# The token mixer of a two-layer trunk: causal convolution shifted and summed by TensorE, score mask added in PSUM, input chunks reordered, attention and convolution heads normed in two steps

## The diff under test

- The input chunks are taken in the order q; k, v and part of gate_b; gate_c; the rest of gate_b; hc. The transposes of q and k come in the middle of the second unit of gate_c.
- The mask is put into PSUM by a bf16 product with an identity ahead of the scores, which add to it; VectorE takes the maximum, and ScalarE the exponentials, straight from PSUM.
- VectorE alone multiplies u by the three taps. TensorE sums them in PSUM: two float32 products with an identity for tap 2, and for each of the other taps three float32 products of 512 columns with shifted identities (`later`). The copies between SBUF areas are gone, and so is GpSimd's part.
- The attention heads are normed and transposed first, then the convolution heads. The output product takes the attention half of the rows of `w_out` for both output halves, then the convolution half.

Core of the diff:

```diff
-CONV_POOL = 2
...
+        taps = [tap1[:], qT[:].rearrange("p a s -> p (a s)").rearrange("p (t c) -> p t c", t=T)]
...
-        CHUNK = [(0, CH), (CH, CH), (C0, CH), (H0, CH), (2 * CH, C0 - 2 * CH)]
-        CONV_CUT = (0, CONV_POOL * HEAD, CW)
+        CHUNK = [(0, CH), (CH, CH), (C0, CH), (H0, CH)]
+        B2_AT, B2_WIDTH = 2 * CH, C0 - 2 * CH
+        B2_UNIT = 6
+        CHUNK_UNIT = (0, 2, 4, 7)
+        CHUNK_BANK = ((0, 1), (2, 3), (0, 1), (3, 2))
+        OUT_ORDER = ((0, 0), (1, 0), (0, 1), (1, 1))
...
-            eng.tensor_tensor(u2, u2, tap(0), ALU.mult)
-            link(eng.tensor_tensor(u1, u1, tap(1), ALU.mult))
-            eng.tensor_tensor(u, u, tap(2), ALU.mult)
-            link(eng.tensor_tensor(u2, u2, u1, ALU.add))
-            link(eng.tensor_tensor(u2, u2, u, ALU.add))
-            eng.tensor_tensor(xn[:, :, AW + a:AW + b], proj[:, :, B0 + a:B0 + b], u2,
-                              ALU.mult).then_inc(s_conv_done[part], 1)
...
-                for part in range(2):
-                    sp.wait_ge(s_u[part], l + 1)
-                for i, us in enumerate(u_shift):
-                    s = i + 1
-                    sp.dma_start(us[s:P, :, :], proj[0:P - s, :, C0:H0]).then_inc(s_shift, 16)
-                    sp.dma_start(us[0:s, 1, :], proj[P - s:P, 0, C0:H0]).then_inc(s_shift, 16)
+                for i, (n, h) in enumerate(OUT_ORDER):
+                    load_unit(sp, (MIX[l] + IN_UNITS + i, 0), src[:, 4 * h:4 * h + 4, n * CH:(n + 1) * CH])
...
-                pool.wait_ge(s_pjo, 4 * l + 1)
-                for i, us in enumerate(u_shift):
-                    pool.memset(us[0:i + 1, 0, :], 0.0)
-                pool.wait_ge(s_pjo, 4 * l + 4)
-                conv_input(pool, l, 0)
-                conv(pool, link, l, 0)
...
+                ahead(base + 7)
                 act.wait_ge(s_qkT, l + 1)
                 act.mul(qT[:, 0:2, :], ps[:, 4, :], HEAD ** -0.5).then_inc(s_qkA, 1)
                 act.copy(kT[:], ps[:, 6, :]).then_inc(s_qkA, 1)
+                copy_out(2)
+                ahead(base + 9)
                 act.activation(table[:], half_neg[:], ACT.Exp)
+                act.wait_ge(s_negm, T * l + 1)
+                exps(1)
+                act.wait_ge(s_negm, T * l + 2)
+                exps(0)
+                act.activation(sink_e[:], sink_d[:], ACT.Exp).then_inc(s_esink, 1)
                 ahead(base + 10)
-                act.wait_ge(s_negm, T * l + 1)
-                exps(1, range(N_Q // 2))
+                probs_out(0)
+                probs_out(2)
                 copy_out(3)
-                exps(1, range(N_Q // 2, N_Q))
-                act.wait_ge(s_negm, T * l + 2)
-                exps(0, range(N_Q))
-                act.activation(sink_e[:], sink_d[:], ACT.Exp).then_inc(s_esink, 1)
-                for g in range(0, 6, 2):
-                    act.wait_ge(s_pT, 6 * l + g + 1)
-                    act.copy(pT[:, PT_AT[g]:PT_AT[g] + 4, :], ps[:, PT_BANK[g], :]).then_inc(s_pTA, 1)
+                probs_out(4)
                 ahead(base + 12)
...
                     last.then_inc(s_hsq, 1)
-                act.wait_ge(s_conv_done[0], l + 1)
-                act.wait_ge(s_conv_done[1], l + 1)
+                turn_hi(3 * l + 1, range(2))
+                act.wait_ge(s_gated, l + 1)
                 act.activation(squared[:, :, AW:D], xn[:, :, AW:D], ACT.Square).then_inc(s_hsq, 1)
-                turn_hi(3 * l + 1, range(4))
...
-                dve.wait_ge(s_score, 3 * l + 1)
-                dve.tensor_tensor(sc[0][:, 0], ps[:, 0, :], wide(mask[:, P:2 * P], 4), ALU.add)
-                dve.tensor_tensor(sc[0][:, 1], ps[:, 1, :], wide(mask[:, P:2 * P], 4), ALU.add).then_inc(s_masked, 1)
-                for i in range(2):
-                    dve.wait_ge(s_score, 3 * l + 2 + i)
-                    dve.tensor_tensor(sc[1][:, 0, 2 * i:2 * i + 2], ps[:, 4 + i, :], wide(mask[:], 2), ALU.add)
-                    last = dve.tensor_tensor(sc[1][:, 1, 2 * i:2 * i + 2], ps[:, 6 + i, :], wide(mask[:], 2),
-                                             ALU.add)
-                link(last)
...
+                    dve.wait_ge(s_score, T * l + T - t)
+                    b = 4 * t
+                    link(dve.tensor_reduce(smax[:, t, :].rearrange("p (i x) -> p x i", x=2),
+                                           ps[:, b:b + 2 * (t + 1), :].rearrange("p b n -> p (b n)").rearrange(
...
+                dve.wait_ge(s_pjo, 4 * l + 4)
+                dve.wait_ge(s_conv, 16 * (l + 1))
+                u, hc = proj[:, :, C0:C0 + CW], proj[:, :, H0:H0 + CW]
+                link(dve.tensor_tensor(u, u, hc, ALU.mult))
+                for i, v in ((2, hc), (1, taps[0]), (0, taps[1])):
+                    dve.tensor_tensor(v, u, conv_row[:, i, :].unsqueeze(1).to_broadcast([P, T, CW]),
+                                      ALU.mult).then_inc(s_tap, 1)
+                ahead(base + 11)
+                attn, conv = slice(0, N_Q), slice(N_Q, NH)
                 dve.wait_ge(s_hsq, 3 * l + 2)
-                dve.tensor_tensor(ssq_h[:, :, 0:N_Q], ssq_h[:, :, 0:N_Q], den[:], ALU.mult)
+                link(dve.tensor_tensor(ssq_h[:, :, attn], ssq_h[:, :, attn], den[:], ALU.mult))
+                head_rsqrt(attn)
+                link(dve.tensor_tensor(rden[:], rden[:], rstd_h[:, :, attn], ALU.mult))
+                by_head(xn[:, :, 0:AW], ps[:, 4:4 + T, :], rden[:]).then_inc(s_xn, 1)
+                turn_lo(3 * l + 1, range(2))
+                dve.wait_ge(s_conv_ps, l + 1)
+                dve.wait_ge(s_last, l + 1)
+                dve.tensor_tensor(xn[:, :, AW:D], ps[:, 2:2 + T, :], proj[:, :, B0:C0], ALU.mult).then_inc(s_gated, 1)
+                ahead(base + 12)
                 dve.wait_ge(s_hsq, 3 * l + 3)
-                link(dve.tensor_reduce(ssq_h[:, :, N_Q:NH], squared[:, :, AW:D].rearrange(
+                link(dve.tensor_reduce(ssq_h[:, :, conv], squared[:, :, AW:D].rearrange(
                     "p t (h d) -> p t h d", d=HEAD), AX, ALU.add))
-                head_rsqrt()
-                link(dve.tensor_tensor(rden[:], rden[:], rstd_h[:, :, 0:N_Q], ALU.mult))
-                for src, dst, scale in ((ps[:, 0:T, :], xn[:, :, 0:AW], rden[:]),
-                                        (xn[:, :, AW:D], xn[:, :, AW:D], rstd_h[:, :, N_Q:NH])):
-                    src, dst = (a.rearrange("p t (h d) -> p t h d", d=HEAD) for a in (src, dst))
-                    dve.tensor_tensor(dst, src, scale.unsqueeze(3).to_broadcast([P, T, N_Q, HEAD]),
-                                      ALU.mult).then_inc(s_xn, 1)
-                turn_lo(3 * l + 1, range(4))
+                head_rsqrt(conv)
+                by_head(xn[:, :, AW:D], xn[:, :, AW:D], rstd_h[:, :, conv]).then_inc(s_xn, 1)
+                turn_lo(3 * l + 1, range(2, 4))
...
+                def scores(t):
+                    width = (t + 1) * P
+                    for g in range(2 * (t + 1)):
+                        pe.matmul(ps[:, 4 * t + g, :], ident_b[:],
+                                  (mask_two if t else mask_own)[:].rearrange("p a b -> p (a b)"),
+                                  start=True, stop=False, skip_group_check=True)
                     for i in range(4):
                         for x in range(2):
                             rows = slice(x * HEAD, (x + 1) * HEAD)
-                            if t == 0:
-                                o = ps[:, x, i * P:(i + 1) * P]
-                            else:
-                                o = ps[:, 4 + 2 * x + i // 2, (i % 2) * S:(i % 2 + 1) * S]
-                            mm = pe.matmul(o, qT[rows, i, t * P:(t + 1) * P], kT[rows, i // 2, 0:(t + 1) * P],
-                                           start=True, stop=True)
-                        if (t == 0 and i == 3) or (t == 1 and i % 2):
-                            mm.then_inc(s_score, 1)
-                chunk(3, 1)
-                chunk(4, 0)
-                pe.wait_ge(s_pjo, 4 * l + 4)
-                for g in range(6):
-                    t = 1 if g < 4 else 0
-                    if g % 4 == 0:
-                        pe.wait_ge(s_exp, 3 * l + 3 - t)
-                    for m in range(4):
-                        n = PT_AT[g] - N_Q * t + m
-                        h, kt = n // (t + 1), n % (t + 1)
-                        mm = pe.transpose(ps[:, PT_BANK[g], m * P:(m + 1) * P],
-                                          sc[t][:, h % 2, h // 2, kt * P:(kt + 1) * P], ident[:])
-                    mm.then_inc(s_pT, 1)
-                pe.wait_ge(s_last, l + 1)
-                for i, t in enumerate((1, 0)):
-                    pe.wait_ge(s_pTA, 3 * l + 2 + i)
-                    pe.wait_ge(s_pTD, 3 * l + 2 + i)
+                            b, m = (4 + 2 * x + i // 2, i % 2) if t else (x, i)
+                            mm = pe.matmul(ps[:, b, m * width:(m + 1) * width],
+                                           qT[rows, i, t * P:(t + 1) * P], kT[rows, i // 2, 0:width],
```

(215 more changed lines are left out.)

56 lines of the change are left out of this document (18 added, 38 removed).

## The computation

```python
proj = rms_norm(x) @ w_in                       # 1024 -> 2304: q 512, k 128, v 128, gate_b, gate_c, hc 512 each
attn = sliding_window_attention(rope(q), rope(k), v, sinks)     # window 128, 8 query heads, 2 key heads
u = gate_c * hc
conv = gate_b * (w[0] * u[t-2] + w[1] * u[t-1] + w[2] * u[t])   # causal, per channel, zeros before the first token
y = rms_norm over each head of 64 of concat(attn, conv)
x = x + y @ w_out
```

## Baseline

| | |
|---|---|
| time, median of 3 runs | 1575.49 us (1574.25 to 1576.34) |
| span of the profiled execution | 1574.1 us |
| TensorE busy | 1449.6 us (92%) |
| VectorE busy | 1160.3 us (74%) |
| ScalarE busy | 963.7 us (61%) |
| GpSimd busy | 36.5 us (2%) |
| TensorE idle just before the transposes of line 1011, waiting for VectorE's `xn` | 68.8 us in all (longest in layer 0 34.3 us, in layer 1 34.5 us) |
| DMA share and granted TensorE clock, 465 to 478 us | 0.85, 0.50 |
| granted TensorE clock, 429 to 447 us and 492 to 515 us | 1.00 and 0.91 |

### One profiled run, no edit

How to read it: one execution, slowest core, us unless ns; L and a number is a source line. 1 busy time by engine, 2 the same in 40 slices (tenths; PEclk the granted TensorE clock), 3 DMA queues, 4 the chain that set the end, 5 groups by cost and what they waited for, 6 DMA issues and landing times.

```text
span 1574.1 us, 20464 instructions
## 1 busy us (share of the span) xinstructions
PE 1449.6 (92%) x7352; PEld 1217.0 (77%) x7352; DVE 1160.3 (74%) x857; ACT 963.7 (61%) x852; POOL 36.5 (2%) x85
## 2 busy tenths in 40 slices
PE   7918999999964799999999999999999999999997
PEld 5817999997853578878878878877887887887885
DVE  5745444444646588888888888888888888888887
ACT  5614433333552477677777767767767767776775
POOL 1020000000001100000000000000000000000000
PEclk9959999999986799999999999999999999999999
DMA  9134555554513299989989979989998998998993
GB/s 337 63 116 152 184 181 182 185 185 164 177 61 126 76 336 373 350 321 357 369 298 375 373 282 364 377 301 355 370 345 325 365 365 299 369 366 296 376 365 143
DMA packets 186978, 432.95 MB, mean 275 GB/s; under 512 B 8226, under 2 KB 10322, under 8 KB 186954
## 3 DMA queue, kind: packets, MB, share of 16 engines
q1 hardware_dynamic: 184906, 429.96, 75.6%
q0 software_dynamic: 576, 2.62, 0.5%
q10 hardware_dynamic: 1472, 0.04, 0.1%
HBM read 429.46 MB, written 1.05 MB: 273 GB/s over the span
## 4 chain that ended last, share of the span: by engine, by line
PE 84%; DVE 7%; ACT 2%; SPq 2%; DMA 2%; issue 2%; DVEq 0%; POOL 0%; ACTq 0%; POOLq 0%
PE ps L985 26%; PE ps L987 26%; PE ps L986 26%; DVE lo L294 3%; SPq L342 2%; DMA u_shift<-proj 2%; PE ps L1160 2%; ACT hi L289 1%; PE ps L1237 1%; PE ps L1235 1%; DVE x_sb L971 1%; DVE smax L781 0%; DVE xT_lo L704 0%; PE ps L1009 0%; SPq L341 0%
## 5 line engine op out<-in xcount | busy, mean ns | idle before, releaser
L294 DVE TENSOR_TENSOR lo<-raw,hi 128x2048 fp32r<-128x2048 f32 x406 | 923.2, 2289 | 261.7 <-ACT hi L289 261.5
L289 ACT CAST hi<-raw 128x2048 fp32r<-128x2048 f32 x406 | 774.7, 1915 | 327.9 <-PE ps L987 325.8
L985 PE MATMUL ps<-hi,xT_hi 128*128 128x512 f32 (+1 forms) x1120 | 442.5, 395 | 16.6 <-DVE lo L294 12.2
L987 PE MATMUL ps<-hi,xT_lo 128*128 128x512 f32 (+1 forms) x1120 | 435.0, 388 | 0.0
L986 PE MATMUL ps<-lo,xT_hi 128*128 128x512 f32 (+1 forms) x1120 | 434.2, 388 | 0.0
L985 PEld LDWEIGHTS ps<-hi,xT_hi 128*128 128x128 f32 x1120 | 211.4, 189 | 65.7 <-DVE lo L294 18.5
L987 PEld LDWEIGHTS ps<-hi,xT_lo 128*128 128x128 f32 x1120 | 211.1, 188 | 44.3
L986 PEld LDWEIGHTS ps<-lo,xT_hi 128*128 128x128 f32 x1120 | 211.7, 189 | 41.2
L985 PE MATMUL ps<-hi,hT_hi 128*128 128x512 f32 x560 | 222.6, 398 | 2.4 <-DVE hT_lo L847 2.4
L987 PE MATMUL ps<-hi,hT_lo 128*128 128x512 f32 x560 | 222.2, 397 | 0.0
L986 PE MATMUL ps<-lo,hT_hi 128*128 128x512 f32 x560 | 222.1, 397 | 0.0
(11 more groups left out here) (198 smaller groups left out, 843.8 us busy)
## 6 DMA issues: line engine op xcount, KB each, us to landing
raw<-in_moe_w_gate SPq DMA_DIRECT2D x114, 1024.0 KB, 7.2
raw<-in_moe_w_up SPq DMA_DIRECT2D x112, 1024.0 KB, 6.8
raw<-in_moe_w_down SPq DMA_DIRECT2D x112, 1024.0 KB, 6.2
raw<-in_w_in SPq DMA_DIRECT2D x18, 1024.0 KB, 5.2
raw<-in_dense_w_gate SPq DMA_DIRECT2D x14, 1024.0 KB, 5.1
raw<-in_dense_w_up SPq DMA_DIRECT2D x14, 1024.0 KB, 5.0
raw<-in_dense_w_down SPq DMA_DIRECT2D x14, 1024.0 KB, 4.8
raw<-in_w_out SPq DMA_DIRECT2D x8, 1024.0 KB, 5.0
```

Source lines behind the costliest of these rows:

```text
L289: act.copy(hi[s % SPLIT][:], raw[s % RAW][:]).then_inc(s_hi, 1)
L294: dve.tensor_tensor(lo[s % SPLIT][:], raw[s % RAW][:], hi[s % SPLIT][:].bitcast(F32), ALU.subtract).then_inc(s_lo, 1)
L985: pe.matmul(out_ap, a_hi, b_hi, start=start, stop=False, **kw)
L987: return pe.matmul(out_ap, a_lo, b_hi, start=False, stop=stop, **kw)
```

## On the chip

Change in run time: -2.8%.

| | before | after |
|---|---|---|
| time, median of 4 runs each | 1574.87 us | 1531.24 us (1529.27 to 1533.13) |
| ratio, 95% interval | | 0.9716 (0.97 to 0.9732) |
| span of the profiled execution | 1574.1 us | 1527.5 us |
| TensorE busy | 1449.6 us | 1462.8 us (96%) |
| VectorE busy | 1160.3 us | 1147.9 us |

The kernel became 2.8% faster. TensorE is busy 13.2 us more, for it now sums the convolution and adds the masks, and the span is 46.6 us shorter: the hole in each mixer is gone.

A forecast was written before the change was run, and what follows sets the result against it. TensorE was taken to set the pace except for one hole per mixer; 61.2 us becoming 35.4 us, less 2 us of additions, gave about 24 us per layer, 47 us in both: 1,528 us, range 1,517 to 1,543.

The forecast's parts named there:

- the hole in each mixer: TensorE's standstill after the values until VectorE has written xn, 34.49 us in layer 1 and 34.3 us in layer 0, would go.
- The sum on TensorE: After the values, TensorE sums the convolution in eight float32 products of 512 columns, 0.85 us each, 6.8 us in all.
- the row it was set beside: In the kernel before, 16 float32 products of 128 columns with weight loads took 5.44 us, 0.34 us each, partly at low clock.
- the attention heads' norm: VectorE's norm of the attention heads after the values, said to be mostly covered by TensorE's sum of 6.8 us.
- VectorE's passes: VectorE's product and taps, four passes of about 1.2 us each, run while TensorE does probabilities and values.
- The additions: Extra time per layer from the mask products and from tighter rotary and bank waits, counted as 2 us.
- The masks: Mask products on TensorE, said to add about 1.4 us per layer.
- rotary and bank waits: Tighter waits for rotary and PSUM banks in the mixer, said to add about 1 us per layer.
- The two stalls behind the transposes: TensorE's waits after the first and second eight transposes of xn, while their result is split, about 2 us each.
- the 47 us: The gain forecast for both layers' mixers together, with the dense and expert parts untouched.
- the 24 us of the sum: Gain forecast per layer: 61.2 us from end of values to last output product becomes 35.4 us, less 2 us of additions.
- the 12.38 us in the chain: In the chain through the hole, time ascribed to the queue, ahead of 13.53 us ascribed to the shift copies.

## Afterwards

### Why the prediction was right

The forecast was 1,528 us with a range of 1,517 to 1,543 us; measured were 1531.24 us.

**Main cause.** The mixer of before copied the convolution's input one token down by a copy of 127 rows between SBUF areas. It ran on about one of sixteen DMA engines (share 0.07, 22 GB/s), held VectorE's convolution back until 29 us after the issue, and left TensorE idle for 34.3 us in layer 0 and 34.5 us in layer 1. The change has no such copy. That this copy was the cause, and not the place of the sum, is shown by three runs, beside which the kernel before took 1577.53 us: with that copy cut into 112 and 15 rows in the kernel before, and nothing else changed, the kernel took 1534.18 us (ratio 0.9725, interval 0.9703 to 0.9746), as much gain as the whole change (0.9716, 0.97 to 0.9732); and with the copies put back into the kernel after it took 1570.38 us (0.9956), and with the same copy cut in two in that kernel 1540.38 us.

**The hole and what fills it.** The prediction took away the hole of 34.5 us per layer and counted 35.4 us from the end of the values to the last output product where there were 61.2 us. The traces have 36.5 us after and 61.3 us before.

**The sum on TensorE.** Eight float32 products of 512 columns were put at 6.8 us, 0.85 us each; they took 6.93 us. That size did not follow from the row it was set beside: four times the 0.34 us of a product of 128 columns is 1.36 us, 10.9 us in all, and that row was taken at a granted clock of 0.69. So a part of the hit is luck. The prediction said that the sum covers most of the attention heads' norm. It covers all of it: `xn` was ready 0.47 us before the sum ended, and with the sum given back to VectorE TensorE waited 6.61 us in the same place. What the prediction did not name is what the sum saves besides. With the copies put back and cut small, and VectorE summing, TensorE waited those 6.61 us and then worked at a granted clock of 0.50, the lower of its two levels (1.2 GHz), for some 9 us; with a second dip later this costs 5.1 us in layer 1, and that kernel took 1540.38 us. In the kernel after the clock stays at 1.00 through that stretch of layer 1.

**VectorE's passes.** Put at about 1.2 us each over 1024 elements, without GpSimd's help, they took 1.22 us.

**The additions.** The masks were put at 1.4 us per layer; their six products stand on the chain with 0.88 and 0.54 us. About 1 us for rotary and bank waits did not come: all that lies ahead of the end of the values grew by 1.2 us in layer 1. The two stalls behind the transposes were put at 2 us each; in layer 1 each is 2.28 us. The written terms add up to 35.2 us, and 2.4 us of additions, where the prediction has 35.4 and 2; the forecast hardly depends on it.

**Where the 47 us were a little off.** The span fell by 46.6 us, the medians by 43.6 us. Layer 1's mixer gave 23.7 us for the 24 us of the sum, all ahead of it 22.6 us. The step that missed is one that the sum had no term for: TensorE's clock behind the first of the new, short stalls. In layer 0 its mean was 0.59 for 4.2 us (windows of the kernel after: stretch, length, busy us and instructions of PE, PEld, DVE, ACT and POOL, granted clock, DMA share, GB/s):

```profile
90.40:94.60 4.20, 4.12 (x11) 3.27 (x12) 4.20 (x3) 1.06 (x1) 0.00 (x0) 0.59 0.00 0
...
447.20:451.40 4.20, 4.11 (x18) 3.43 (x19) 4.20 (x3) 1.06 (x1) 0.00 (x0) 1.00 0.00 0
```

The same code in layer 1 got 18 products into 4.2 us, in layer 0 11: seven products of 0.23 us, 1.6 us. The four executions of the kernel after differ in the clock too: two took 1529.3 and 1529.4 us at a mean clock of 0.989, two 1533.0 and 1533.1 us at 0.986 and 0.985, and the profile is of one of the shorter two. That the clock is the rest of the difference is not shown, for only one of the four has a trace.

**What the prediction read wrongly.** It called the 12.38 us in the chain the queue's and the 13.53 us behind them the copies'. The total was right, the names were not: both hung on the one copy of 127 rows. The issue of 12.38 us was that of a 2 KB copy behind it. With the long copy cut in two it took 0.81 us, and VectorE could begin 6.9 us after the first issue. The forecast of the time did not hang on this, since both pieces went away, but the advice would have: it missed that three lines of diff give the same time. The rest of the rewrite nets to about zero against them. Inside the new structure, norming in two steps is worth about 9 us (with one norm the kernel took 1540.31 us) and TensorE's sum about 8 us against quick copies, and yet the total equals that of the old structure with quick copies. The new order takes hc last, so that the convolution's input is ready only at 433.8 us, 3.4 us before the values end, where it was ready 9.7 us before them (448.9 us against 458.6 us). VectorE's product that makes it, before and after:

```profile
447.42 1.50 DVE L250 TENSOR_TENSOR proj<-proj 128x768 f32<-128x768 f32 x1
...
432.55 1.22 DVE L796 TENSOR_TENSOR proj<-proj 128x1024 f32<-128x1024 f32 x1
```

With one norm and the sum on TensorE, 14.7 us pass from the end of the values to the transposes of `xn` (6.9 us of sum, 7.74 us of wait); in the old structure with quick copies it is 12.30 us. So the late input is a candidate for what the two gains are paid with, but that is not shown: no run here undid the order alone, and the two gains need not add up.

### What to carry to other kernels

Where a DMA stands on the chain, look at its share and its GB/s before anything is redesigned around it: a share of 0.07 for half a megabyte says one engine, and a count of rows with no divisor that suits (127) can be cut into one that has it (112) and a rest. Where a long issue stands in a chain, ask what was issued just before it. And a product that TensorE does while it would wait anyway can be better than free: the 6.93 us of sums replaced a wait of 6.61 us, and the half clock behind that wait, which cost 5.1 us in layer 1, went with it.

### What the runs showed of the hardware

- A copy of 127 rows between SBUF areas, 508 KB, ran at 22 GB/s with a DMA share of 0.07 (449 to 465 us, its start included; 25 GB/s from 457 to 465 us); copies of 112, 15 and 126 rows ran together with a share of 0.64 at 184 GB/s. The Trainium skill ("DMA: Bandwidth & Descriptors", "Specifications") gives about 27 GiB/s for one engine; the 22 to 25 GB/s of this copy stay below that.
- A DMA of 2 KB issued right behind that copy kept the queue for 12.38 us in layer 1 and 14.26 us in layer 0, and for 0.81 us in layer 1 with the copy cut in two. What the queue waits for inside the issue is not seen in a trace.
- VectorE's passes over 1024 elements take 1.22 us, those of before over only 768 took 1.36 to 1.53 us. With the copy cut in two in the kernel before they are again 1.36 to 1.53 us for 768 elements, with GpSimd at work on the other 256 at the same time; in the kernel after with the copies put back, VectorE alone took 1.22 us for the same passes over 1024. The Trainium skill ("SBUF — State Buffer", "Terms") says that VectorE and GpSimd share a pair of ports that one of them holds for a whole instruction; the rows agree as far as VectorE's smaller passes are the longer ones beside GpSimd's, but they don't show for how long either holds the ports, and no run here gave GpSimd's part to VectorE alone in the old structure.
- A float32 product shows as two instructions in the trace; with 512 columns the pair takes 0.86 us on the chain, where one float32r product of 512 columns takes 0.23 us, both at a granted clock of 1.00.
- After a stall of TensorE of 2.28 us the granted clock was 0.59 in the mean of 4.2 us in layer 0 and 1.00 in layer 1, with the same work before and behind it. After its longer waits for `xn` in layer 1 the transposes ran at 0.50 (after 6.61 us: eight in 1.94 us; after 7.74 us and after 12.30 us: 16 in 3.65 us) and, after 34.49 us, at 0.55 (16 in 3.44 us).
